# Weight quadrants of a Strassen-Winograd feed-forward product asked for at the operand's completion, with one sum and one split moved between tiles

### What does this kernel compute?

```python
def hybrid_layer(x, ...):
    ...                                   # window attention and mLSTM, mixed by gates
    x = x + mixed @ w_out
    u = jax.nn.relu(rmsnorm(x, norm_ffn) @ w_ff1)     # 1024 -> 4096
    return x + (u * u) @ w_ff2                        # 4096 -> 1024
```

### Which lines change?

Three things move, in the first part of each layer. First, the queue of SyncE asks for all four weight quadrants at once, before the first chunk of the second block, as soon as the operand is complete (`s_u`); before, two of them were asked for between that block's two chunks and two after the second chunk. Second, the sum W12 + W22 is made by VectorE in the first block, ahead of the split of the second block's last chunk, and no longer in the split of the second product's weights. Third, the split of the third product's weights (B_SUM3), which stood at the head of `ff_st`, now stands between tiles of `ff_in`'s second block: on ScalarE after tile 2's turn, on VectorE ahead of tile 3's sums. This third move acts in all parts that go through `ff_st`, not in the first ones alone.

```diff
+        FIRST_GROUPS = [plan[f"ff_st{l}0"]["group"] for l in range(2)]
+        U_MADE = {"ff_in00": 15 * KT, "ff_in10": 21 * KT}
...
                         c = g["c0"] + b * g["chunks"] + s
                         if c < SLOTS:
                             continue
-                        if name in ("ff_in00", "ff_in10") and (b, s) == (1, 1):
-
-                            sp.wait_ge(s_tile, g["t0"])
-                            quadrant_loads(name, range(2))
+                        if name in ("ff_in00", "ff_in10") and (b, s) == (1, 0):
+
+                            sp.wait_ge(s_u, U_MADE[name])
+                            quadrant_loads(name, range(4))
                         wait_used(sp, c - SLOTS)
                         chunk(name, s, b)
-                if name in ("ff_in00", "ff_in10"):
-
-                    sp.wait_ge(s_tile, g["t0"] + 4)
-                    quadrant_loads(name, range(2, 4))
-                elif name.startswith("ff_in") and name != f"ff_in0{FF_PARTS - 1}":
+                if name.startswith("ff_in") and name not in U_MADE and name != f"ff_in0{FF_PARTS - 1}":
...
                             upper(b, m - 1)
+                        if (b, m) == (1, 2):
+                            split("ff_st" + name[-2:], 0, 0)
...
                 elif name.startswith("ff_st"):
-                    for s in range(len(PRODUCTS)):
+                    for s in range(1, len(PRODUCTS)):
                         split(name, 0, s)
...
+            def first_sum(q):
+
+                for j in range(2):
+                    dve.wait_ge(s_quad[j], 64 * (q + 1))
+                tt(W12, W12, W22, ALU.add).then_inc(s_wsum, 1)
+
             def weights_lower(c, q, i):
 
                 if i == B12_22:
-                    for j in range(2):
-                        dve.wait_ge(s_quad[j], 64 * (q + 1))
-                    tt(W12, W12, W22, ALU.add).then_inc(s_wsum, 1)
+                    if q not in FIRST_GROUPS:
+                        first_sum(q)
                     dve.wait_ge(s_wsum, 3 * q + 1)
...
                 for s in range(len(PRODUCTS)):
-                    split(name, 0, s)
+                    if s:
+                        split(name, 0, s)
...
                         if in_two and m == 2:
+                            first_sum(q)
                             split(name, b, 1)
                         if m > 1:
                             lower(b, m - 2)
+                        if (b, m) == (1, 3):
+                            split("ff_st" + name[-2:], 0, 0)
```

### Where does the old version spend its time?

One profiled execution on the slowest core, in us unless ns is written; L12 is line 12 of the kernel. 1 busy time (PEld: TensorE's weight loads), 2 busy tenths in 40 slices (PEclk: granted clock), 3 DMA queues, 4 the chain that ended last, 5 costly groups with the idle time before them and its releaser, 6 DMA issues.

```text
span 2901.9 us, 38609 instructions
## 1 busy us (share of the span) xinstructions
PE 2866.1 (99%) x16106; PEld 2366.1 (82%) x16106; DVE 1694.3 (58%) x2470; ACT 1227.0 (42%) x1882; POOL 74.1 (3%) x63
## 2 busy tenths in 40 slices
PE   7999999999999999999999999999999999999999
PEld 6778887888887777888888877888888877887887
DVE  6776665655255656533335764666674663656677
ACT  5555422235233333532224455454444455444444
POOL 0000011110000000000000000000000000000000
PEclk9999999999999999999999999999999999999999
DMA  8443355542432222233332222234423222234323
GB/s 307 163 137 117 117 187 183 185 139 88 101 99 66 78 69 76 69 106 95 101 102 84 85 87 73 88 102 131 131 80 103 77 84 73 88 117 131 103 88 115
DMA packets 224637, 320.93 MB, mean 111 GB/s; under 512 B 16496, under 2 KB 123344, under 8 KB 223568
## 3 DMA queue, kind: packets, MB, share of 16 engines
q1 hardware_dynamic: 207504, 266.96, 28.7%
q0 software_dynamic: 11888, 49.29, 5.4%
q10 hardware_dynamic: 5072, 2.23, 0.3%
HBM read 308.98 MB, written 2.11 MB: 107 GB/s over the span
## 4 chain that ended last, share of the span: by engine, by line
PE 91%; DVE 4%; ACT 2%; DMA 1%; issue 1%; ACTq 0%; SPq 0%; DVEq 0%
PE G L2403 47%; PE G L2410 16%; PE G L2462 5%; PE G L2356 4%; PE G L2445 4%; PE X L2356 4%; PE X L2729 1%; DMA raw<-in_hgrn_w_in 1%; PE G L2428 1%; PE X L2507 1%; PE X L2743 1%; DVE w_lo L1440 1%; PE X L2829 1%; PE X L2839 1%; PE G L2785 1%
## 5 line engine op out<-in xcount | busy, mean ns | idle before, releaser
L2403 PE MATMUL G<-u_hi,w_hi 128*128 128x512 f32 x2096 | 835.4, 399 | 1.9 <-issue 1.9
L2403 PE MATMUL G<-u_hi,w_lo 128*128 128x512 f32 x2096 | 818.1, 390 | 0.0
L2403 PE MATMUL G<-u_lo,w_hi 128*128 128x512 f32 x2096 | 817.7, 390 | 0.0
L1440 DVE TENSOR_TENSOR w_lo<-raw,w_hi 128x2048 fp32r<-128x2048 f32 (+3 forms) x210 | 472.0, 2249 | 439.6 <-ACT w_hi L747 438.6
L747 ACT CAST w_hi<-raw 128x2048 fp32r<-128x2048 f32 (+3 forms) x214 | 401.8, 1878 | 424.2 <-DMA raw<-in_w_ff 145.5
L2403 PEld LDWEIGHTS G<-u_hi,w_hi 128*128 128x128 f32 x2096 | 393.9, 188 | 89.2 <-issue 9.3
L2403 PEld LDWEIGHTS G<-u_hi,w_lo 128*128 128x128 f32 x2096 | 393.9, 188 | 84.8
L2403 PEld LDWEIGHTS G<-u_lo,w_hi 128*128 128x128 f32 x2096 | 394.4, 188 | 78.4 <-issue 1.4
L2243 DVE TENSOR_TENSOR hid_f<-silu_g,G 128x512 f32<-128x512 f32 x44 | 30.1, 687 | 169.9 <-PE G L2403 156.7
L1564 DVE SCALAR_TENSOR_TENSOR acc<-ada_raw,cond,acc 128x512 f32<-128x512 f32 x140 | 105.2, 751 | 13.8 <-DMA ada_raw<-in_ada_w 3.9
L2445 PE MATMUL G<-u_hi,w_hi 128*128 128x256 f32 x384 | 109.2, 284 | 2.8 <-DVE u_lo L1710 2.8
(11 more groups left out here) (512 smaller groups left out, 4723.7 us busy)
## 6 DMA issues: line engine op xcount, KB each, us to landing
raw<-in_ffn_w_in SPq DMA_DIRECT2D x88, 512.0 KB, 4.8
ada_raw<-in_ada_w POOLq DMA_DIRECT2D x40, 1024.0 KB, 5.7
raw<-in_w_ff SPq DMA_DIRECT2D x72, 512.0 KB, 4.4
raw<-in_w_in SPq DMA_DIRECT2D x56, 512.0 KB, 4.2
raw<-in_attn_w_in SPq DMA_DIRECT2D x96, 256.0 KB, 3.7
raw<-in_ffn_w_out SPq DMA_DIRECT2D x40, 512.0 KB, 4.7
raw<-in_hgrn_w_in SPq DMA_DIRECT2D x32, 512.0 KB, 4.9
yT<-in_w_ff SPq DMA_DIRECT2D x28, 512.0 KB, 7.6
```

Source lines behind the costliest of these rows:

```text
L1440: tt(w_lo[slot][:, 0:nk, 0:w], raw[slot][:, 0:nk, 0:w], w_hi[slot][:, 0:nk, 0:w].bitcast(F32), ALU.subtract).then_inc(s_lo, 1)
L2403: ins = mm(G[0:c1_ - c0, m, :], w[iw][:, k, c0:c1_], xs[ix][:, x0(b) + kk, :], start=first, stop=last, skip_group_check=True)
```

### How long did it take before?

| | |
|---|---|
| time, median of 3 (lowest to highest) | 2903.53 us (2900.95 to 2904.97) |
| the profiled execution's own time | 2903.78 us |
| its span in the profile | 2901.9 us |
| TensorE matmul (PE) busy | 2866.1 us, 99% |
| VectorE (DVE) busy | 1694.3 us, 58% |
| ScalarE (ACT) busy | 1227.0 us, 42% |
| granted TensorE clock | 0.999 |
| DMA, mean over the span | 111 GB/s |
| chain that ended last | PE 91%, DVE 4%, ACT 2%, DMA 1%, issue 1% |

### What did the forecast say?

The prediction took TensorE, 99% busy, to bound the kernel. New waits of 11.4 us less 5.4 us given back made +6 us, so 2909.5 us, between 2902.5 and 2916.

### Did it help?

The edit hardly moved the run time (+0.31%).

| | before | after |
|---|---|---|
| median of 8 (lowest to highest) | 2905.15 us (2900.95 to 2909.25) | 2913.82 us (2911.78 to 2916.29) |
| profiled execution's own time, span | 2903.78, 2901.9 us | 2911.78, 2910.0 us |
| PE busy | 2866.1 us | 2868.2 us |

The ratio is 1.0031, 95% interval 1.002 to 1.0042: the changed kernel is slower by some 9 us (5.8 to 12.2). Each experiment shifts them again by a few lines.

What follows compares the result with a forecast made beforehand.

Steps and rivals of the forecast that it cites:

- The new wait: Head of the second block, each layer: chunk there near 1926.3, ready 1930.6, PE free at 1924.94; wait some 5.7 us.
- The way that was named to a faster kernel: Chunk lands beside the quadrants by about 1920, no new wait, 6.1 us saved: 2897.5 us; over 0.2% faster: 0.05.
- The credit for the moved sum and split: Before the third product: PE's 3.0 us stop per layer shrinks, giving back 2.7 us per layer, 5.4 in all.
- The sum: Both layers: new waits less credit, 11.4 - 5.4 = +6 us, so 2909.5 us; slower had 0.53.

### Why was the prediction right in sign and near in size, and where its sum was not?

**The main cause.** The change put four weight quadrants, 4 MB, ahead of a 1 MB weight chunk that the next block of matmuls needs, on the same queue, and let them start only when the operand is complete. The chunk's cast, which had run before the operand was complete, began 18.1 us after it (1905.39 to 1923.5), and TensorE waited 8.0 and 7.6 us for it in the two layers. With the chunk alone put back ahead of the quadrants, and everything else of the change kept, the kernel took 2896.26 us, against 2913.82 with the change and 2905.77 without it. With the queue's part of the change alone the kernel took 2916.17 us. The loss is the order of asking; the other two moves are no part of it. Within that, the chunk was both asked for later, after the operand, and put behind 4 MB. The first alone would have cost nothing, by an estimate that no run tests: in the kernel before, a chunk asked for at 1999.1 us with nothing ahead of it began its cast at 2004.2, 5.1 us later; asked for at 1905.4 and with 4.2 us for cast and subtraction it would have been ready near 1914.7, and TensorE needed it at 1919.8.

**The new wait: right in kind, too small.** The prediction took 15.7 us from the operand's completion to the chunk's landing and got a wait of 5.7 us per layer. It had read 15.3 us from the slices in which the same amount of data moved in the kernel before, from first byte to last; where the other 0.4 comes from it does not say. After the change the data itself was no slower, some 14.6 us for the quadrants and the chunk, but the bytes began more than 1 us after the first ask, and the chunk landed some 2.4 us after its last bytes were sent: 18.1 from ask to landing, and waits of 8.0 and 7.6 us. The trace of the kernel before could have told this: there the ten transfers were asked for from 1999.1 us on, and the last, asked for at 2004.3, landed 11.6 us later, 16.8 us in all. The way that was named to a faster kernel, a chunk that lands early beside the quadrants, did not come about: the last quadrant landed near 1920.8 us and the chunk, asked for behind it, at 1923.5. The Trainium skill, "DMA: Bandwidth & Descriptors", section "Queues, rings and completion order", says that each DMA engine consumes descriptors in ring order, though a later one may finish its write first; here the trace agrees with the order, with 13.9 us from the ninth ask (1909.65) to the landing at 1923.5.

**The clock: left out.** During the wait the granted clock fell from 1.00 to 0.50, from 2.4 to 1.2 GHz, and the block of 96 matmuls took 24.0 and 24.3 us in the two layers, not 21.8. With the wait filled by 32 matmuls whose result nobody reads, the clock stayed at 1.00 and the block took 22.05 and 22.07 us, with the chunk as late as in the changed kernel. This term, 2.2 and 2.5 us, was missing from the sum. The Trainium skill, "TensorE: Matmul & The Clock Gate", section "What's actually happening", has it that the throttled state is the default and activity releases it; the trace agrees, since work that nobody needs kept the granted clock at 1.00.

**The credit for the moved sum and split: near in size, wrong in its cause.** The prediction subtracted 2.7 us per layer for the two moves, because in the kernel before TensorE stood still for 3.0 us ahead of the third product. The stop did vanish, with 3.3 us. But with the queue's part alone, sum and split in their old places, it shrank to 0.4 us in the first layer and vanished in the second: the late block gave ScalarE and VectorE the time that the moves were to give. Two waits in one chain are not added; the new one hid the old one. With the chunk put back ahead of the quadrants the two stages in which the change acts, measured from the last stretch of the first block to the next part's first block, took 4.7 us less than in one profile of the kernel before and 7.7 less than in another. That gain belongs to the two moves and the earlier quadrants together; no run has the moves without the earlier quadrants, so their shares are not shown.

**The sum.** Per layer it was 5.7 - 2.7 = 3.0 us, 6 in all; by the traces it is 8.0 + 2.2 - 3.3 = 6.9 in the first layer and 7.6 + 2.5 - 3.3 = 6.8 in the second. The two stages cost 13.7 us against one profile of the kernel before and 10.7 against another, in which the clock fell after the 3.0 us stops too. The median moved by 8.7 us only. In the profiles less time passed ahead of the stages, in code that is the same: they began at 1895.05 us with the change, and at 1900.18 and 1897.97 in two profiles without it. That the predicted rise of 6 us and its 2909.5 us came near the measured 8.7 and 2913.82 rests partly on this, and that part is luck: no term of the sum stands for it. Whether those 3 to 5 us are chance or belong to the program is open: three variants of the kernel began there at 1896.3 to 1899.0.

### What carries over to other kernels?

A prefetch moved forward in a queue moves what stands behind it backward: before asking earlier for something large, look at what the next stage needs first, and count from the ask to the landing (18.1 us here), not over the slices in which data flows (14.6). A stall that vanishes after a change was not necessarily removed by it; a longer wait upstream can hide it, and only a run with one part of the change alone tells. When TensorE sets the kernel's time, a new wait costs its length and, where the granted clock falls during it, as in the 8.0 us here, some time in the work after it: 2.2 us.

### What of the hardware was not expected

The clock's reaction to a stop of the same length varies between executions: after 3.0 us of standing still it fell to 0.50 in one profile of the kernel before, for 1.3 to 1.6 us of loss each time, and not in another. After 8.0 and 7.6 us it fell both times, and 4 to 5 us of work passed before it came back.

The end of a transfer is spread out. In the landing records of the changed kernel's trace, 31 of the 32 signals by which the chunk's two transfers report had come by 1922.16 us; the cast waited for the last, at 1923.51. Why one came 1.35 us behind the others no run here shows.
